# Prompt attention A: the output rows leave PSUM by ScalarE instead of VectorE

**Trace summary.** How to read it: one execution, slowest core, us unless ns; L and a number is a source line. 1 busy time by engine, 2 the same in 40 slices (tenths; PEclk the granted TensorE clock), 3 DMA queues, 4 the chain that set the end, 5 groups by cost and what they waited for, 6 DMA issues and landing times. The chain is left out here.

```text
span 3766.4 us, 59284 instructions
## 1 busy us (share of the span) xinstructions
PE 3446.6 (92%) x22922; PEld 2971.8 (79%) x22922; DVE 1698.1 (45%) x2822; ACT 1075.9 (29%) x2054; POOL 478.4 (13%) x188
## 2 busy tenths in 40 slices
PE   8998887887999999999799978868978999999998
PEld 6886776766899999998588867755657899999997
DVE  5423886445444444444212166643432544444445
ACT  3002664433321111112200056642332212221112
POOL 2110000002111111111212100000002111111110
PEclk9999999998999999999889989988999999999999
DMA  4224443973011111110212153427763111111111
GB/s 151 94 83 93 96 94 136 336 275 124 30 38 45 45 45 45 33 45 12 71 59 93 60 100 79 90 57 237 277 225 107 34 45 45 39 39 45 45 50 51
DMA packets 286683, 344.89 MB, mean 92 GB/s; under 512 B 157312, under 2 KB 206496, under 8 KB 286560
## 3 DMA queue, kind: packets, MB, share of 16 engines
q1 hardware_dynamic: 266448, 303.98, 26.1%
q10 hardware_dynamic: 17824, 31.02, 2.3%
q0 software_dynamic: 2304, 8.39, 0.7%
HBM read 299.36 MB, written 43.98 MB: 91 GB/s over the span
## 5 line engine op out<-in xcount | busy, mean ns | idle before, releaser
L879 DVE SCALAR_TENSOR_TENSOR h_rows<-m_dn,m_factor,h_rows 128x512 f32<-128x512 f32 x576 | 429.0, 750 | 313.3 <-PE m_dn L146 313.3
L144 PE MATMUL m_dn<-m_wa,m_wb 128*128 128x512 f32 x1152 | 449.9, 391 | 0.5 <-DVE h_rows L879 0.2
L146 PE MATMUL m_dn<-m_wa,m_wb 128*128 128x512 f32 x1152 | 449.4, 390 | 0.0
L145 PE MATMUL m_dn<-m_wa,m_wb 128*128 128x512 f32 x1152 | 449.3, 390 | 0.0
L863 DVE TENSOR_TENSOR m_rows<-m_rows 128x384 f32<-128x384 f32 x192 | 165.5, 862 | 455.8 <-ACT m_rows L754 455.8
L144 PE MATMUL m_up<-b_xt_hi,m_wa 128*128 128x384 f32 x768 | 258.7, 337 | 7.4 <-DVE m_wb L869 4.5
L144 PE MATMUL m_up<-c_xt_hi,m_wa 128*128 128x384 f32 x768 | 257.7, 336 | 7.4 <-DVE m_wb L869 4.5
L146 PE MATMUL m_up<-b_xt_hi,m_wa 128*128 128x384 f32 x768 | 258.2, 336 | 0.0
L145 PE MATMUL m_up<-b_xt_lo,m_wa 128*128 128x384 f32 x768 | 258.0, 336 | 0.0
L146 PE MATMUL m_up<-c_xt_hi,m_wa 128*128 128x384 f32 x768 | 257.3, 335 | 0.0
L145 PE MATMUL m_up<-c_xt_lo,m_wa 128*128 128x384 f32 x768 | 257.2, 335 | 0.0
(11 more groups left out here) (315 smaller groups left out, 6850.9 us busy)
## 6 DMA issues: line engine op xcount, KB each, us to landing
da_k_tiles<-in_cache_a_k SPq DMA_DIRECT2D x64, 512.0 KB, 5.8
da_v_tiles<-in_cache_a_v SPq DMA_DIRECT2D x64, 512.0 KB, 5.3
m_up_raw<-in_w_up SPq DMA_DIRECT2D x32, 1024.0 KB, 5.3
m_dn_raw<-in_w_down SPq DMA_DIRECT2D x32, 1024.0 KB, 4.9
db_k_tiles<-in_cache_b_k SPq DMA_DIRECT2D x64, 512.0 KB, 5.2
db_v_tiles<-in_cache_b_v SPq DMA_DIRECT2D x64, 512.0 KB, 4.5
qkv_w_raw<-in_w_qkv_a SPq DMA_DIRECT2D x24, 512.0 KB, 3.9
m_rows<-o_scratch SPq DMA_DIRECT2D x18, 512.0 KB, 3.6
```

The lines of the kernel that those rows point to most:

```text
L144: pe.matmul(out, lh, rh, start=start, stop=False)
L145: pe.matmul(out, lh, rl, start=False, stop=False)
L146: return pe.matmul(out, ll, rh, start=False, stop=stop)
L879: dve.scalar_tensor_tensor(hc, dns[n % 3], r2[:, r:r + 1], hc, ALU.mult, ALU.add).then_inc(s_de, 1)
```

**Timings so far.**

| what | value |
|---|---|
| time, median of 3 runs | 3768.91 us (3765.61 to 3772.4) |
| profiled execution, span | 3766.4 us |
| busy over the span: PE, DVE, ACT | 3446.6, 1698.1, 1075.9 us |
| stage "pa", 349 to 616 us: PE, DVE, ACT busy | 229.21, 219.98, 170.94 us of 267 |
| TensorE's granted clock in that stage | 0.96 of full speed |

**Task.**

```python
def diff_attend(q, q_pos, k, v, k_pos, lam):
    s = jnp.einsum('bqhmd,bkhmd->bhmqk', q, k, preferred_element_type=jnp.float32)
    s = s * (A_HEAD_DIM ** -0.5)
    mask = (k_pos[None, :] // CHUNK) <= (q_pos[:, None] // CHUNK)
    p = jax.nn.softmax(jnp.where(mask, s, NEG), axis=-1)
    w = p[:, :, 0] - lam * p[:, :, 1]
    return jnp.einsum('bhqk,bkhe->bqhe', w.astype(v.dtype), v)
```

**Patch.** In stage "pa" the instruction that scales the output tile by the inverse row sum and writes it from PSUM to `o_rows` moves from VectorE's list to ScalarE's. On ScalarE it stands behind the second exponential of tile s+1 and ahead of the copies of tile s's turned weights, and the last one of a turn stands at the turn's end. Stage "pb" keeps its order.

```diff
             def run(turn):            # ScalarE
                 for s in range(2 * QT):
                     for m in range(2):
...
                         if turn.has_next(s):
                             exp(turn, s + 1, m)
+                        if not fox and m and s:
+                            outputs(turn, s - 1)
                         if fox or m:
                             weights_out(act, copy, turn, s, m if fox else 0, lambda n: not fox or n % 2 == 0)
                 if fox:
                     outputs_T(turn, 2 * QT - 1)
+                else:
+                    outputs(turn, 2 * QT - 1)
...
+            def outputs(turn, s):
+                t, d, par, it = tiles[s], s % QT, s // QT, turn.it
+                act.wait_ge(s_pv, it * (2 * QT) + (s + 1))
+                act.wait_ge(s_f, it * (4 * QT) + (2 * s + 1))
+                if d == 0:
+                    act.wait_ge(s_of, it * 2 + (par + 1))
+                act.activation(ost[:, par, t, :], O[:, 0, :], ACT.Copy, scale=rinv[:, 2 * d:2 * d + 1]).then_inc(s_oe, 1)
...
             def outputs(turn, s):     # VectorE
...
-                if fox:
-                    dve.wait_ge(s_f, it * (2 * QT) + (s + 1))
-                    dve.tensor_tensor(...)
-                else:
-                    dve.tensor_scalar(ost[:, par, t, :], O[:, 0, :], rinv[:, 2 * d:2 * d + 1], None,
-                                      ALU.mult).then_inc(s_oe, 1)
+                dve.wait_ge(s_f, it * (2 * QT) + (s + 1))
+                dve.tensor_tensor(...)
...
-                    if not fox and s:
-                        outputs(turn, s - 1)
-                for s in range(2 * QT - (2 if fox else 1), 2 * QT):
-                    outputs(turn, s)
+                if fox:
+                    for s in range(2 * QT - 2, 2 * QT):
+                        outputs(turn, s)
```

More of the change, by code:

```diff
@@ L1322, in outputs @@
                 t, d, par, it = tiles[s], s % QT, s // QT, turn.it
-                dve.wait_ge(s_ob if fox else s_pv, it * (2 * QT) + (s + 1))
+                dve.wait_ge(s_ob, it * (2 * QT) + (s + 1))
                 if d == 0:
                     dve.wait_ge(s_of, it * 2 + (par + 1))
-                if fox:
-                    dve.wait_ge(s_f, it * (2 * QT) + (s + 1))
-                    dve.tensor_tensor(ost[:, par, t, :].rearrange("p (s e) -> p s e", s=2),
-                                      O[:, 1, :].rearrange("p (s e) -> p s e", s=2),
-                                      rinv[:, 2 * d:2 * d + 2].unsqueeze(2).to_broadcast([P, 2, 64]),
-                                      ALU.mult).then_inc(s_oe, 1)
-                else:
-                    dve.tensor_scalar(ost[:, par, t, :], O[:, 0, :], rinv[:, 2 * d:2 * d + 1], None,
-                                      ALU.mult).then_inc(s_oe, 1)
+                dve.wait_ge(s_f, it * (2 * QT) + (s + 1))
+                dve.tensor_tensor(ost[:, par, t, :].rearrange("p (s e) -> p s e", s=2),
+                                  O[:, 1, :].rearrange("p (s e) -> p s e", s=2),
+                                  rinv[:, 2 * d:2 * d + 2].unsqueeze(2).to_broadcast([P, 2, 64]),
+                                  ALU.mult).then_inc(s_oe, 1)
             def run(turn):
```

**Outcome.** About level: a run takes 0.15% more time than it did.

| what | before | after |
|---|---|---|
| time, median of 20 runs each | 3768.4 us (3760.23 to 3778.94) | 3773.32 us (3766.91 to 3780.81) |
| ratio of the runs, 95% interval | 1 | 1.0015 (1.0008 to 1.0022) |
| profiled execution, span | 3766.4 us | 3773.3 us |
| DVE and ACT busy over the span | 1698.1, 1075.9 us | 1678.8, 1090.5 us |
| stage "pa", first score product to start of last output write | 346.5 to 614.5, 268.0 us | 346.4 to 616.9, 270.5 us |

The kernel became slower by 0.15%, 3 to 8 us of 3768 by the interval. The first fence is the groups by line of stage "pa" after the change, 346 to 618 us: one of VectorE and two of ScalarE, with busy time and mean, then the idle time before them and who ended it.

The account below looks back on a forecast made before the run. It took the order of VectorE's and TensorE's lists in stage "pa", not one engine's busy time, as the bound; the terms summed to between -2 and +1 us of 3768.9, giving 3768 us, range 3758 to 3775.

Parts of the forecast that it names:

- If VectorE bounded every tile, 22 us less; it does not.: Stage "pa", all tiles: were VectorE the bound, losing 22.1 us of writes would end the kernel near 3747 us; rejected.
- In the tiles with few keys ScalarE's high part uses up the slack.: Stage "pa", tiles with few keys: ScalarE's added write (0.27 us) spends the 0.31 us before VectorE's low part; nearly no gain.
- Four turns pay 0.27 us each.: Stage "pa", turn ends: added write delays ScalarE's copy of turned weights, about 0.27 us per turn, 1.1 us in all.
- The last head keeps a gain of 1 to 2 us.: Second head of the last turn, without kq units: some tiles gain 0.3 us each, 1 to 2 us together.

**Why the prediction was wrong.**

**The main cause, shown.** TensorE's next value product needs two things, the turned weights in SBUF and an empty PSUM buffer for the output. Before, ScalarE brought the first and VectorE the second, side by side; with the change ScalarE brings both in series. Where TensorE has other work in between, this is hidden. It isn't hidden where a turn of the loop ends, nor in the last head, which has no kq units (the turning of the next head's keys and queries). At these places the step from one tile to the next became 0.26 to 0.27 us longer with the clock alike, and fell back to within 0.01 us of before where the write was put back on VectorE. With the stage run nine times in one kernel, each stage became 2.9 us longer (258.99 to 261.88 us, from the first to the last tile's reciprocal), 1.55 us of it at three turn ends and 0.87 in the last head. With 11 of the 64 writes put back on VectorE, those of the last head and one at each turn end, 1.6 of the 2.9 us were gone, and the single kernel stood at 1.0004 (0.9995 to 1.0013) of before. This cause is shown for the stage; it accounts for about 3 of the 4.9 us between the medians of the whole kernel.

**"If VectorE bounded every tile, 22 us less; it does not."** Right. VectorE was freed of 22.1 us in the stage, its waits grew from 39.2 to 57.5 us, and the stage became no shorter. The Trainium skill says on the page "Perfetto Trace Analysis", section "Optimizing Scalar/DVE Operations", that with a saturated VectorE "offloading some work to Scalar" may make sense, and in "Optimization Strategies" that the engines to work on are those that block the critical path. VectorE was busy in 219.98 of 267 us, moving work off it gained nothing, and this trace agrees with the second statement: VectorE's row maxima already waited for TensorE 35 times in the kernel before, 26.1 us together.

**"In the tiles with few keys ScalarE's high part uses up the slack."** Right in effect, not in the reason. In these tiles VectorE's low part of the turned keys or queries needs ScalarE's high part, and the prediction let the delayed ScalarE eat the 0.31 us between them. After the change the high part still ended 0.29 us ahead: before, ScalarE had idled 0.28 us ahead of the exponential in front of it, and after the change it did not idle there. What the low part follows is VectorE's own row maximum. The gain is small all the same: outside the turn ends and the last head the steps from tile to tile moved by -0.14 to +0.12 us and add up to 0.14 us longer.

**"Four turns pay 0.27 us each."** Right in mechanism: from the second exponential to the value product the time rose from 1.52 to 1.78 us. As a whole the term was mis-sized. An inner turn end costs 0.37 us with the clock alike, 0.26 by the write in series and 0.11 by a reciprocal that starts later for a reason not shown. Measured, the three cost 1.55 us together, since they also spent more time at half clock (14.4 us in place of 12.1). Behind the last tile of the last turn it was 0.33 us.

**"The last head keeps a gain of 1 to 2 us."** This is the step that failed, and it turned the sign. It was argued from what that head lacks (no high part to be late for), and overlooked what the kq units also do: they fill TensorE's list between the scores and the value product, and so give ScalarE its time. Without them the value product comes 1.79 us behind the exponential, just when the copies are done, and a write ahead of them is paid in full by TensorE: 0.78 us more for the head at full clock, and 0.87 us on the mean of nine. With this term at +0.8 and the others as forecast, the sum is about 2 us slower instead of about level. The measured 3773.32 us lies inside the stated range, but that is the range's width and no merit: the direction was wrong, and more than half of the measured 4.9 us is not in the sum even so.

**What stays open.** The stage accounts for about 3 us: 2.9 between the first and last tile's reciprocals and some 0.3 from there to the last write (2.2 us before, 2.5 after). The measured difference is 4.9 us between medians, 3 to 8 by the interval, so the stage alone lies at its lower end. In the traces of the changed kernel later stages took 4.3 and 7.2 us longer than in the one of before, but with the write moved behind the copies, the same instructions, only 1.1 us; that looks like the scatter of single executions (18.7 us between the extremes of 20 runs of the kernel before), and isn't shown to be more. With nine stages the medians differ by 14.4 us where the traced stages differ by 26, in four runs that each spread over 10 to 21 us; the two traced executions themselves differ by 20.4 us. No run made the write longer, so that the loss grows with its length isn't shown either.

**What to carry to other kernels.**

Before work moves from one engine to another, list for each later consumer which engines release it: two releases that came from two engines side by side cost more when one engine gives both in series and the consumer has nothing else to do meanwhile, even if that engine has idle time on the whole. Check the seams (loop ends, last iterations, heads without filler work) by themselves, since slack that the steady state shows comes from filler that is missing there. A difference of 0.1% drowns in the scatter of the whole kernel; repeating the one stage nine times in one kernel and reading each stage from the trace showed it clearly.

**What the runs showed of the hardware.**

TensorE's granted clock fell from full speed (2.4 GHz) to half (1.2 GHz) for stretches of some us at and behind places where TensorE had idled, above all at turn ends (on the mean 12.1 of the 15.0 us of a stage, in the kernel before with nine stages); where they fell differed between traces of one kernel. Here is one of the changed kernel, windows of 2 us (busy time of PE, PEld, DVE, ACT and POOL, then the granted clock):

```profile
588.00:590.00 2.00, 1.18 (x6) 0.85 (x5) 1.55 (x2) 1.18 (x3) 0.00 (x0) 1.00 0.02 4
590.00:592.00 2.00, 1.92 (x7) 1.75 (x7) 1.93 (x5) 1.46 (x5) 0.00 (x0) 0.59 0.00 0
592.00:594.00 2.00, 2.00 (x11) 1.99 (x11) 1.03 (x2) 0.94 (x2) 0.00 (x0) 0.56 0.00 0
594.00:596.00 2.00, 2.00 (x14) 1.74 (x14) 1.17 (x3) 1.61 (x6) 0.89 (x1) 1.00 0.00 0
```

TensorE had been busy for 1.18 of 2 us before the clock fell. The nine stages of the kernel before spent between 6.8 and 21.9 us at half clock, yet their lengths differ by only 1.6 us, so most of it did not lengthen the stage. The step from the last tile of a turn to the first of the next took 6.19 us with none of it at half clock and with 1.1 us, and 7.03 with 3.4 us and with 4.2. ScalarE's scaled write of a 128x128 tile from PSUM took 359 ns on the mean and VectorE's 346, where ScalarE's plain copy of the same size took 270 to 280 ns at the turn ends.
